# RWKV weight splitting: the low parts of the key and value weights move from VectorE to GpSimd, from the second quad on

### Which function is being tuned?

```python
h = _rmsnorm(x, norm_mix[l])
proj = h @ w_in[l]
gla_p, rwkv_p, gate_p = _split(proj, (GLA_WIDTH, RWKV_WIDTH, 2 * D_MODEL))
...
z = z + (_token_shift(z) - z) * rwkv_mu[l].astype(f32)
r, k, v, wl, al, gl = _split(z, RWKV_SIZES)
...
y = _rwkv7_scan(r4, decay.reshape(hs), k4, v4, -kk, kk * a4)
```

### Which lines change?

From the second quad on (q of 1, 2, 3) GpSimd subtracts the high part from the raw weight, in the rounds in which VectorE did it. The first quad's low parts stay on VectorE. GpSimd's program now walks the streams `value` and `lora` beside `front`. Waits and semaphores are the same as before.

```diff
--- before.py
+++ after.py
@@ -1279,6 +1279,19 @@
         def _(pool):
             G = nc.gpsimd
 
+            def low(name, q, j):
+                for n, part in enumerate(w_halves):
+                    pool.wait_ge(wh[name].sem, wh[name].count(f"{n}", QP * q + j))
+                    G.tensor_tensor(w_low[name][j][:, part], w_raw[j][:, part], w_high[name][j][:, part].bitcast(F32), ALU.subtract).then_inc(wl[name].step(f"{n}"), 1)
+
+            def lora(u):
+                q = u // QUARTERS
+                return _rounds(*([] if u % QUARTERS or not q else [(K_SPLITS[0], lambda: low("k", q, 0))]))
+
+            def value(u):
+                q = u // QUARTERS
+                return _rounds(*([] if u % QUARTERS or not q else [(r, lambda j=j: low("v", q, j)) for j, r in enumerate(V_SPLITS)]))
+
             def front(u):
                 def masked_norms():
                     pool.wait_ge(df.sem, df.count("norm_inv", u))
@@ -1286,7 +1299,7 @@
                         pool.wait_ge(di.sem, di.count("scores_b", u - 1))
                     mask, norms = cst["strict64f"][:].rearrange("p (o t) -> p o t", o=1), norms_of(u).rearrange("p (c o) -> p c o", o=1)
                     G.tensor_tensor(by_chunk(norm_mask), mask.to_broadcast([P, N, C]), norms.to_broadcast([P, N, C]), ALU.mult).then_inc(gf.step("norm_mask"), 1)
-                return _rounds((11, masked_norms))
+                return _rounds((11, masked_norms), *([] if u % QUARTERS or not u else [(K_SPLITS[1], lambda: low("k", u // QUARTERS, 1))]))
 
             G.memset(cst["restart"][:], 1.0).then_inc(cleared, 1)
             pool.wait_ge(cleared, 1)
@@ -1295,7 +1308,7 @@
             G.tensor_copy(base_t[:], cst["ident32"][:].rearrange("p (o t) -> p o t", o=1).to_broadcast([P, N, BASE])).then_inc(cleared, 1)
             for x in (ka, solve_t[0], solve_t[1], own_scores):
                 G.memset(x[:], 0.0).then_inc(cleared, 1)
-            _walk((front, 2))
+            _walk((front, 2), (value, 2), (lora, 3))
 
         @block.scalar
         def _(act):
@@ -1463,12 +1476,10 @@
                     V.tensor_tensor(w_low[name][j][:, part], w_raw[j][:, part], w_high[name][j][:, part].bitcast(F32), ALU.subtract).then_inc(wl[name].step(f"{n}"), 1)
 
             def lora(u):
-                q = u // QUARTERS
-                return _rounds(*([] if u % QUARTERS else [(K_SPLITS[0], lambda: low("k", q, 0))]))
+                return _rounds(*([(K_SPLITS[0], lambda: low("k", 0, 0))] if u == 0 else []))
 
             def value(u):
-                q = u // QUARTERS
-                return _rounds(*([] if u % QUARTERS else [(r, lambda j=j: low("v", q, j)) for j, r in enumerate(V_SPLITS)]))
+                return _rounds(*([(r, lambda j=j: low("v", 0, j)) for j, r in enumerate(V_SPLITS)] if u == 0 else []))
 
             def front(u):
                 q, h = u // QUARTERS, u % QUARTERS
@@ -1566,7 +1577,7 @@
                         dve.wait_ge(ao.sem, ao.count("up", q))
                         dve.wait_ge(do.sem, do.count("rk", q))
                         V.tensor_tensor(r_own[:, pairs_of(q), :], r_own[:, pairs_of(q), :], up_own[:], ALU.mult).then_inc(do.step("r_up"), 1)
-                return _rounds((0, log_decay), (1, sums), *([] if h else [(K_SPLITS[1], lambda: low("k", q, 1))]), (2, centre), (3, gains), (8, keys), (8, modified), (9, previous), (9, rates), (10, scaled),
+                return _rounds((0, log_decay), (1, sums), *([(K_SPLITS[1], lambda: low("k", 0, 1))] if u == 0 else []), (2, centre), (3, gains), (8, keys), (8, modified), (9, previous), (9, rates), (10, scaled),
                                (10, inverse_norms), (11, carry))
 
             def inverse(u):
```

### Where does the old version spend its time?

The page is one execution under the profiler, slowest core; times in us unless marked ns, Lnnn a source line. Parts: engine busy times, 40 slices in busy tenths (PEclk is TensorE's granted clock), DMA queues, the critical chain, the costliest instruction groups (busy, mean ns, idle before and its releaser), DMA issues. The chain is left out here.

```text
span 957.1 us, 36602 instructions; the slowest of 8 cores (935.5 to 957.1 us)
## 1 busy us (share of the span) xinstructions
PE 869.6 (91%) x16421; PEld 711.4 (74%) x16421; DVE 604.9 (63%) x1448; ACT 499.6 (52%) x1062; POOL 19.8 (2%) x28
## 2 busy tenths in 40 slices
PE   3999998998899989989999999899896899999997
PEld 3878777997787878878788888778786455457786
DVE  4765456426575787567777667776776224159896
ACT  6743456324545665554665466556653312147784
POOL 0000000001000000000000000000000000000000
PEclk9999997887887999999979999999998799999999
DMA  8600035611000010000110000000003954779991
GB/s 273 197 1 1 1 99 185 248 52 50 25 15 14 26 31 10 21 26 3 29 28 21 20 15 26 26 3 4 4 4 117 337 179 164 245 264 331 346 344 73
DMA packets 19387, 92.33 MB, mean 96 GB/s; under 512 B 3232, under 2 KB 12320, under 8 KB 14752
## 3 DMA queue, kind: packets, MB, share of 16 engines
q1 hardware_dynamic: 19232, 90.01, 28.3%
HBM read 89.47 MB, written 0.52 MB: 94 GB/s over the span
## 5 line engine op out<-in xcount | busy, mean ns | idle before, releaser
L1053 PE MATMUL r_ps<-hT_high,r_w_parts 128*128 128x256 f32 x1024 | 240.2, 310 | 10.6 <-ACT r_work L1335 9.8
L1053 PEld LDWEIGHTS r_ps<-hT_high,r_w_parts 128*128 128x128 f32 x1024 | 180.8, 202 | 17.4 <-issue 10.7
L1053 PE MATMUL r_ps<-hT_low,r_w_parts 128*128 128x256 f32 x512 | 150.4, 294 | 0.3 <-issue 0.3
L1053 PEld LDWEIGHTS r_ps<-hT_low,r_w_parts 128*128 128x128 f32 x512 | 104.0, 203 | 0.5 <-issue 0.5
L1972 DVE TENSOR_TENSOR t_w_low<-w_tail,t_w_high 128x1024 fp32r<-128x1024 f32 x64 | 74.1, 1219 | 7.1 <-ACT t_w_high L1890 7.1
L1155 PE MATMUL r_zxl<-r_inv,r_belowT 32*32 32x16 f32 x4096 | 51.1, 182 | 22.4 <-issue 16.3
L1407 ACT ACTIVATE r_prod<-r_zxl 128x128 f32<-128x128 f32 x64 | 17.6, 275 | 92.6 <-PE r_zxl L1155 92.1
L1155 PEld LDWEIGHTS r_zxl<-r_inv,r_belowT 32*32 32x32 f32 x4096 | 43.2, 108 | 29.9 <-issue 17.9
L1890 ACT ACTIVATE t_w_high<-w_tail 128x1024 fp32r<-128x1024 f32 x64 | 63.3, 1057 | 3.2 <-PE t_ps L1825 3.2
L1686 DVE SCALAR_TENSOR_TENSOR r_state<-r_ab,r_small,r_faded 128x64 f32<-128x64 f32 x120 | 28.1, 275 | 34.4 <-PE r_ab L1253 34.0
L1439 ACT ACTIVATE r_faded<-r_state,r_small 128x64 f32<-128x64 f32 x120 | 35.2, 340 | 25.0 <-DVE r_state L1686 21.2
(11 more groups left out here) (368 smaller groups left out, 2042.0 us busy)
## 6 DMA issues: line engine op xcount, KB each, us to landing
w_tail<-in_w_tail SPq DMA_DIRECT2D x22, 2048.0 KB, 11.5
w_gla<-in_w_gla SPq DMA_DIRECT2D x7, 2048.0 KB, 9.9
x<-in_x SPq DMA_DIRECT2D x8, 512.0 KB, 13.4
r_spare<-in_w_rwkv_v SPq DMA_DIRECT2D x32, 128.0 KB, 2.5
r_work<-in_w_gates SPq DMA_DIRECT2D x2, 2048.0 KB, 10.0
r_spare<-in_w_gates SPq DMA_DIRECT2D x2, 2048.0 KB, 14.0
r_spare<-in_w_rwkv_k SPq DMA_DIRECT2D x24, 128.0 KB, 2.7
w_gla<-in_w_gla_k SPq DMA_DIRECT2D x1, 2048.0 KB, 17.6
```

The source lines that it names most:

```text
L1053: mm = pe.matmul(out[:, pair_cols(j)], x[:, kt, :], y[:, kt, tok], start=kt + n == 0, stop=kt + n == KT + 1)
```

### How fast was the old version?

| | before |
|---|---|
| time, median of 3 runs | 962.59 us (958.1 to 964.03) |
| the profiled execution | 958.98 us, span 957.1 us |
| PE (TensorE matmul) busy | 869.6 us, 91% |
| PEld (TensorE weight load) busy | 711.4 us, 74% |
| DVE (VectorE) busy | 604.9 us, 63% |
| ACT (ScalarE) busy | 499.6 us, 52% |
| POOL (GpSimd) busy | 19.8 us, 2%, 28 instructions |

### What did the forecast say?

The prediction took TensorE to bound the RWKV stage from its second group of weights on. From 962.6 us it took 2.8 us of gain and added 0.5 us of loss: about 960.3 us, between 953 and 967.

### What happened to the run time?

New time over old: 0.994, so faster.

| | before | after |
|---|---|---|
| time, median of 20 runs each | 959.47 us | 953.27 us |
| ratio after to before | | 0.994, 95% interval 0.9913 to 0.9966 |
| DVE busy, profiled execution | 604.9 us | 597.9 us |
| POOL busy, profiled execution | 19.8 us | 53.2 us |

The kernel is 0.6% faster, about 5.8 us (0.6% of 959.5), between 3.3 and 8.3 us by the interval. The ratio leaves out executions in which the granted clock of some cores was lower and the time longer; the two medians, taken over all 20, are 6.2 us apart. The forecast gain was 2.3 us.

A forecast was written before the change was run, and what follows sets the result against it.

The forecast's parts named there:

- the moved 16.5 us of work: RWKV stage, second group of weights on: 24 of 32 subtractions leave VectorE, 24 x 0.686 us, 16.5 us of work.
- up to 18 us of stops: VectorE's stops before the subtractions, waiting for ScalarE's high part with other work queued, go: up to 18.0 us in all.
- about two thirds: Share of TensorE's waits for the state, 4.2 us in all, that the forecast expected to gain: 2.5 to 3 us.
- a ceiling of 4.2 us: From 225 to 730 us TensorE waited for the state 7 times, 4.2 us; taken as the most that could be gained.
- the start: The time of the kernel before from which the forecast subtracted its gain: 962.6 us.
- The penalty of a later low part: GpSimd's pair takes about 2.1 us, not 1.3; low part some 0.7 us later, delaying next weights' load; some 0.5 us lost.
- The two waits of its weight load: TensorE's weight load waited for low parts only twice, 2.7 us over the stage, so the products seemed far enough behind.
- The way to "slower" in the forecast: GpSimd and VectorE slow each other, or low parts land on TensorE's path: 8.5 us more, 971 us; slower by over 1%: 0.08.

### Why the kernel got faster, and why the forecast was half of it

**The cause.** TensorE bounds the RWKV stage (busy 41.63 of the 45 us from 455 to 500 us), and it waited where VectorE's update of the recurrence's state stood in VectorE's queue behind the weight subtractions. The change took those subtractions out of that place. TensorE's waits for VectorE in the recurrence fell from 6.7 us to 1.3 us, the mean of eight cores, and the kernel from 959.47 to 953.27 us, ratio 0.994 (0.9913 to 0.9966).

**Both the stop and the work count.** The forecast took the moved 16.5 us of work and up to 18 us of stops as two things that VectorE is rid of. (Of these 18.0 us, 4.7 us belong to the first quad and stayed.) The cleanest comparison is among kernels in which GpSimd has next to nothing to do. With the subtractions all but gone from both engines TensorE's waits for VectorE in the recurrence were 1.1 us; with other work of the same length in their old place, and no stop, 3.9 us; and 6.7 us in the kernel before, with work and stops. So the work made 2.8 us of waits and the stops in front of it another 2.8 us. The stop acted through the work: in the slowest core of the kernel before, nine waits stood behind a pair of subtractions, five of them with a stop ahead of the pair, and the longest was 1.06 us where a pair takes 1.29 us. By this count, which is worked out and not measured, each of them needed the work, and a stop by itself would have made none. One of the waits that had no stop ahead of it, in the kernel before, VectorE and then TensorE:

```profile
350.77 1.29 DVE L1463 TENSOR_TENSOR r_w_parts<-r_spare,r_w_parts 128x512 fp32r<-128x512 f32 x2
351.99 0.47 DVE L1686 SCALAR_TENSOR_TENSOR r_state<-r_ab,r_small,r_faded 128x64 f32<-128x64 f32 x2
```

```profile
352.51 0.34 PE L1232 MATMUL r_ab<-r_state,r_aprev 64*64 64x64 f32 x8 [0.97 <-DVE r_state L1686]
```

With GpSimd's subtractions left in, either part brought the old time back: 1.0026 of the time before with VectorE's stop alone (it waits for ScalarE's high part and then does nothing; waits of 4.5 us), 1.0007 with work alone (6.1 us). In both, VectorE's operations ran beside GpSimd's and were longer (the key mix took 21.1 and 18.8 us, where it took 13.9 us before and 16.1 us in the changed kernel), so those two figures hold contention, the two engines' slowing of each other, as well.

**It is the place, not the engine.** With all 32 subtractions left on VectorE and only moved one round later, behind the state update, the waits were 1.1 us and the kernel took 0.9913 (0.9862 to 0.9964). That edit needs no GpSimd, and its interval overlaps that of the change.

**The gain was mis-sized.** The term that failed is "about two thirds" of a ceiling of 4.2 us. The forecast counted only TensorE's waits for the state, as the row named them, and called it the ceiling. The subtractions also delayed another step of the same recurrence, named r_u in the profile (1.9 us in the slowest core between 225 and 740 us, of which 0.4 us stayed), which is the same cause under another name. And the part that goes was not two thirds: nearly all went, 5.4 of 6.7 us. That these 5.4 us lie close to the 5.8 us measured is no proof of the size, since TensorE's whole standstill in the stage fell by 3.2 us only (51.6 to 48.4).

**The time was in the range by little.** The forecast was 960.3 us, between 953 and 967, and 953.27 us were measured. Of the 7.0 us between them 3.1 us come from the start, 962.6 us as the median of three runs where twenty gave 959.5, and 3.9 us from the gain, 2.3 us against 6.2 us between the medians. With 0.3 us less the time would have been out of the range; that it was not is luck.

**The penalty of a later low part.** Put at 0.5 us, this step cost nothing that can be told from zero. GpSimd's subtraction took 1.28 us in the median, not the 1.04 us that was read off its masked product. So a pair lasts 2.5 us and more where VectorE took 1.3 us. TensorE's waits for low parts stayed at 0.6 to 0.7 us, and in the changed kernel none of them was for a low part from GpSimd. The two waits of its weight load, 2.7 us, from which the forecast took its comfort lie at 223 and 235 us in the slowest core: they are the first quad's, which the change leaves alone. For the other quads there was none before.

**VectorE was not relieved of 16.5 us.** The forecast took the moved work as gone from VectorE. Its busy time fell by 7.0 us, 604.9 to 597.9 us. Summed by operation over the eight cores' mean, the subtractions fell from 20.8 to 5.3 us, but others grew while GpSimd ran. The product of the centred rates went from 11.2 to 14.3 us, the key mix from 13.9 to 16.1 us, and a copy of 128x8 elements from 2.6 to 4.7 us. The way to "slower" in the forecast, that the two engines slow each other, was real, but it did not reach TensorE's waits for the recurrence, which were 1.3 us. With GpSimd's subtractions cut to one column of 128 the grown operations were back at their old length, those waits were 1.1 us and all named waits fell by 0.5 us.

**What contention cost the changed kernel is open.** That same edit brought the time to 0.9858 (0.9781 to 0.9936) and TensorE's whole standstill in the stage from 48.4 to 44.4 us. With other work in the place of the subtractions, it brought the time from 1.0007 (0.9963 to 1.0052) to 0.9902 (0.984 to 0.9964). Both pairs point to a gain near 1% from taking GpSimd's work away, more than the change itself gave. Each pair's intervals overlap, if only by their ends in the second, and the standstill that went has no named releaser, so the mechanism is not shown.

**Where contention did reach TensorE.** With GpSimd subtracting beside VectorE, both released by the same high part, the kernel took 1.0401 of the time before. TensorE's waits for VectorE in the recurrence were 19.1 us, since there the slowed operation was the one ahead of the state.

**The share of the clock is open too.** With GpSimd subtracting beside VectorE the RWKV stage, from its first matmul to the last of the recurrence, took 600.0 us and not 576.1 us. TensorE stood still 9.0 us longer (51.6 to 60.6) and its matmuls kept it busy 14.9 us longer, with 54.0 us lost to a lower granted clock where the kernel before lost 35.3 us. So there the longer matmuls took more than the waits themselves. For the change the stage was 8.8 us shorter: 3.2 us less standstill and 5.6 us less busy time, with 25.6 us lost to the clock. These are single profiled executions, whose mean spans differ by 10.8 us, while over 20 runs the kernel gained 5.8 us. How much of the usual gain comes by the clock is not settled: between 225 and 740 us its cost differs from core to core between 12 and 33 us in the changed kernel.

### What carries over to other kernels?

When an in-order engine serves a recurrence that the bound engine waits for, look at what stands in its queue right ahead of each step of the recurrence, stops and work alike, and first try to move that by a round. Add up all waits that go back to one late engine, under all their names, before calling one of them a ceiling. Where work goes to GpSimd, ask which VectorE operations will run at that moment, and keep those ahead of a dependent step clear of it.

### What did the runs show of the hardware?

**GpSimd and VectorE make each other's operations longer.** VectorE's timeline in the changed kernel, and GpSimd's:

```profile
474.20 0.84 DVE L1507 COPY r_small<-r_work 128x8 f32<-128x8 f32 x1
475.08 1.72 DVE L1513 TENSOR_TENSOR r_work<-r_work,r_small 128x520 f32<-128x520 f32 x1
```

```profile
473.09 3.16 POOL L1285 TENSOR_TENSOR r_w_parts<-r_spare,r_w_parts 128x512 fp32r<-128x512 f32 x2 [5.99 <-ACT r_w_parts L1322]
480.68 2.52 POOL L1285 TENSOR_TENSOR r_w_parts<-r_spare,r_w_parts 128x512 fp32r<-128x512 f32 x2 [4.43 <-ACT r_w_parts L1322]
```

The copy took 0.84 us and not 0.16, the product 1.72 us and not 0.70; GpSimd's own pair took 3.16 us where the next one took 2.52 us. In this kernel VectorE's transposes beside the second pair kept their length:

```profile
480.88 0.89 DVE L1642 STREAM_TRANSPOSE branch_a<-r_kbar 64x256 f32<-64x256 f32 x2
```

The Trainium skill, "SBUF — State Buffer", section "Who interferes with whom", says that a VectorE instruction with two SBUF inputs contends with a GpSimd instruction that reads SBUF, that one in a two-port mode contends too, and that one with at most one SBUF input outside those modes does not. It calls the shared ports an exclusive lock, so that the order of issue decides who blocks. These rows agree on the slowed two-input product and the untouched transpose; the slowed copy fits the page's two-port modes, though no row names a mode.

**GpSimd's two-input operation costs more than the nearest row.** Its product of two broadcast operands took 1.042 us for 128x512 elements, its plain subtraction of the same size 1.264 us at the least. The Trainium skill, "GPSIMD Engine Reference", section "3.1 Elementwise — side-by-side cycle accounting", gives about 2.6 cycles an element for a tensor_tensor; at the page's 1.2 GHz and 512 elements a partition that makes an estimate of 1.11 us, between the two.

**A short stop of TensorE can stand right before a stretch at the lower clock.** Busy time by stretch in the kernel before, with the granted clock as the third number from the end:

```profile
480.00:482.00 2.00, 0.89 (x70) 0.71 (x65) 1.97 (x7) 0.00 (x0) 0.00 (x0) 1.00 0.20 61
482.00:493.00 11.00, 11.00 (x249) 9.90 (x243) 6.46 (x17) 7.38 (x19) 0.00 (x0) 0.53 0.12 28
493.00:500.00 7.00, 6.94 (x264) 6.12 (x258) 5.99 (x19) 6.31 (x16) 0.00 (x0) 1.00 0.02 5
```

TensorE stood still for 1.11 us of the first 2 us, and the granted clock then was 0.53, in the main the lower of its two levels (1.2 GHz, not 2.4), for 11 us in which it was busy throughout. That one follows the other is seen here; that the stop is the cause was not tested. It fits the kernel with GpSimd beside VectorE: the clock cost 33.9 us in the three stretches with subtractions (310 to 352, 445 to 503 and 595 to 645 us), where in the kernel before it cost 10.5 us, both as the mean of the eight cores.
